# The first block of a two-layer hybrid kernel in another order, with half of a remainder pass on GpSimd

### What is the reference?

```python
shift, scale, gate = jnp.split((c @ w_ada + b_ada)[:, None, :], 3, axis=-1)
h = _layer_norm(x) * (1.0 + scale) + shift          # (1, 1024, 1024)
p = h @ w_in + b_in
...
u = centred_conv3(p_hy, conv_w, conv_b)
v, x1, x2 = jnp.split(u, 3, axis=-1)
filters = implicit_filters(S, ...)                   # sine network, then h @ w4, times exp(-t |delta|)
z = v
for o, gate_o in enumerate((x1, x2)):
    z = gate_o * (bidirectional_long_conv(z, filters[:, o, 0], filters[:, o, 1]) + filt_bias[o] * z)
y_hy = z * jax.nn.silu(g_hy)
```

### What was edited?

- `x_columns`: three of the second half's eight column groups go ahead of the transposes of the modulation, and ScalarE's list is put in another order: the first two decays go behind the rounding of h, `round_weights(0)` ahead of the second half's deviations, the sine of the third layer and `round_weights(1)` behind the last columns.
- The remainders of h's tokens 512 to 1023 are subtracted by GpSimd (four operations of 128x1024) and not by VectorE.
- Stage 0's filter rows are spread over both halves of `project(1)`; VectorE folds them in pairs as they come.
- Stage 1's rows come in the order 1, 3, 5, 7, 0, 4, 2, 6: four between the last four leaves of the filter transform before, four in `project(4)`; VectorE folds each as it comes.
- Half tiles of `project(5)` stand between `forward(3, ...)` leaves 3 and 4 and after leaf 7, half tiles of `project(13)` between `forward(6, ...)` leaves 1 and 2 and after leaf 7.

```diff
@@ -275,6 +275,12 @@
     spilled = nc.dram_tensor("filter_spectra", (2, P, 8 * CH), fp32, kind="Internal").ap()
     T_ALL = 16 + TILES
     X1, X2, GHY = 4, 8, 12
+    ROW_ORDER = (tuple(range(NT)), (1, 3, 5, 7, 0, 4, 2, 6))
+
+    def row_banks(stage, n):
+
+        b = 0 if stage and n < 4 else 4 + 2 * (n % 2)
+        return PS[:, b:b + 2, :]
 
     def spectrum(order, l):
         if order == 0:
@@ -306,7 +312,7 @@
         fn_mm, fn_arg, fn_sin = s("fn_mm"), s("fn_arg"), s("fn_sin")
         var, std, nmr_ready, norm_a = s("var"), s("std"), s("nmr"), s("norm_a")
         mod_done, mod_taken, col_done, modT_ready, gate_out, hyc_ready = s("mod_done"), s("mod_taken"), s("col"), s("modT"), s("gate_out"), s("hyc")
-        tr_done, xt_taken, hT_ready, h_hi, h_rest = s("tr"), s("xt"), s("hT"), s("h_hi"), s("h_rest")
+        tr_done, xt_taken, hT_ready, h_hi, h_rest, h_rest_late = s("tr"), s("xt"), s("hT"), s("h_hi"), s("h_rest"), s("h_rest_late")
         f_mm, dec_ready, f_ready, hl_ready, hs_mm, hs_ready = s("f_mm"), s("dec"), s("f_ready"), s("hl"), s("hs_mm"), s("hs")
         zl_ready, zs_mm, z_taken, prod, iv_mm, iv_ready, z1_ready = s("zl"), s("zs_mm"), s("z_taken"), s("prod"), s("iv_mm"), s("iv"), s("z1")
         w_hi, w_rest, proj_mm, p_ready, conv_done, t_done, row_ready = s("w_hi"), s("w_rest"), s("proj"), s("p"), s("conv"), s("t"), s("row")
@@ -411,6 +417,10 @@
             pool.wait_ge(mod_done, 4)
             load_chunk(4)
             load_chunk(5)
+            for c in range(4):
+                hi, lo = K.h_parts[c]
+                pool.wait_ge(h_hi, 5 + c)
+                nc.gpsimd.tensor_tensor(lo[:, :, 512:S], hT[:, 2 * c:2 * c + 2, 512:S], hi[:, :, 512:S].bitcast(fp32), ALU.subtract).then_inc(h_rest_late, 1)
             for T in range(2, 5):
                 rest(T)
             for n in range(2):
@@ -440,18 +450,27 @@
                     last = nc.tensor.matmul(PS[:, h, :], wf[0:n, layer, :], src[0:n, h * 512:(h + 1) * 512], start=True, stop=True)
                 last.then_inc(fn_mm, 1)
 
-            def filter_rows(stage, t):
-                g, a = 2 * stage, 1 - stage
-                if stage == 0 and t == 0:
+            def filter_rows(stage, n):
+                t, a, banks = ROW_ORDER[stage][n], 1 - stage, row_banks(stage, n)
+                if stage == 0 and n == 0:
                     pe.wait_ge(fn_sin, 3)
                     pe.wait_ge(xt_taken, 16)
                     pe.wait_ge(filt_in, 16 * 6)
-                bank_free(g, t)
+                if stage == 0:
+                    bank_free(0, n)
+                elif n == 0:
+                    pe.wait_ge(row_ready, 3)
+                elif n < 4:
+                    pe.wait_ge(f_ready, 8 + n)
+                elif n < 6:
+                    pe.wait_ge(hs_ready, 3 + n)
+                else:
+                    pe.wait_ge(f_ready, 7 + n)
                 for d in range(2):
-                    last = nc.tensor.matmul(PS[:, 4 + 2 * (t % 2) + d, :], h3[HD * d:HD * d + HD, t * P:(t + 1) * P], w4[a][HD * d:HD * d + HD, :],
+                    last = nc.tensor.matmul(banks[:, d, :], h3[HD * d:HD * d + HD, t * P:(t + 1) * P], w4[a][HD * d:HD * d + HD, :],
                                             start=True, stop=(d == 1 or t > 0))
                 if t == 0:
-                    last = nc.tensor.matmul(PS[:, 4, :], ident[0:1, :], bias_rows[a][0:1, :], start=False, stop=True)
+                    last = nc.tensor.matmul(banks[:, 0, :], ident[0:1, :], bias_rows[a][0:1, :], start=False, stop=True)
                 last.then_inc(f_mm, 1)
 
             def modulation(pair):
@@ -473,9 +492,10 @@
                         if k == KT - 1:
                             last.then_inc(mod_done, 1)
 
-            def x_columns(h):
+            def x_columns(first, last_one):
+                h = first // 8
                 pe.wait_ge(norm_a, 4 * (h + 1))
-                for n in range(8 * h, 8 * h + 8):
+                for n in range(first, last_one):
                     if n >= 3:
                         pe.wait_ge(xt_taken, n - 2)
                     for i in range(4):
@@ -517,29 +537,33 @@
                     last = nc.tensor.transpose(PS[:, 2 * (T % 2) + i // 4, i % 4 * P:(i % 4 + 1) * P], ub[:, i * P:(i + 1) * P], ident)
                 last.then_inc(t_done, 1)
 
-            def project(T, filter_stage=None):
-                pe.wait_ge(w_rest, T + 1)
-                if T == 0:
-                    pe.wait_ge(fn_arg, 3)
-                if T == 1:
-                    pe.wait_ge(mod_taken, 6)
-                if T >= 2:
-                    if T - 2 < X2:
-                        pe.wait_ge(row_ready, T - 1)
-                    elif T - 2 < GHY:
-                        pe.wait_ge(conv_done, T - 1)
-                    else:
-                        pe.wait_ge(p_ready, T - 1)
-                for h in range(2):
+            def project(T, halves=(0, 1), rows=()):
+                rows = dict(rows)
+                if 0 in halves:
+                    pe.wait_ge(w_rest, T + 1)
+                    if T == 0:
+                        pe.wait_ge(fn_arg, 3)
+                    if T == 1:
+                        pe.wait_ge(mod_taken, 6)
+                    if T == 4:
+                        pe.wait_ge(f_ready, 12)
+                    if T >= 2:
+                        if T - 2 < X2:
+                            pe.wait_ge(row_ready, T - 1)
+                        elif T - 2 < GHY:
+                            pe.wait_ge(conv_done, T - 1)
+                        else:
+                            pe.wait_ge(p_ready, T - 1)
+                for h in halves:
                     for k in range(KT):
                         if T == 0 and k % 2 == 0:
-                            pe.wait_ge(h_rest, 4 * h + k // 2 + 1)
+                            pe.wait_ge(h_rest_late if h else h_rest, k // 2 + 1)
                         if h == 1 and k == 4 and 1 <= T <= X2:
                             to_rows(T - 1)
                         last = split_product(nc, PS[:, 2 * (T % 2) + h, :], tuple(v[:, k * P:(k + 1) * P] for v in w_parts[T % 2]),
                                              tuple(v[:, k % 2, h * 512:(h + 1) * 512] for v in K.h_parts[k // 2]), k == 0, k == KT - 1)
-                        if filter_stage is not None and h == 0:
-                            filter_rows(filter_stage, k)
+                        if (h, k) in rows:
+                            filter_rows(*rows[h, k])
                     last.then_inc(proj_mm, 1)
 
             pe.wait_ge(row1_in, 16 * 16)
@@ -548,29 +572,35 @@
             network(0)
             network(1)
             modulation(0)
-            x_columns(0)
+            x_columns(0, 8)
             pe.wait_ge(row0_in, 16 * 3)
             nc.tensor.transpose(PS[:, 7, 0:128], rows[:, 0, :], ident).then_inc(rows_tr, 1)
             network(2)
             modulation(1)
+            x_columns(8, 11)
             pe.wait_ge(mod_taken, 4)
             for k in range(16):
                 e, c0 = k // 4 % 2, k // 8 * 512 + k % 4 * P
                 last = nc.tensor.matmul(PS[:, 2 + e, k:k + 1], mod[64 * e:64 * e + 1, c0:c0 + P], one[64 * e:64 * e + 1, 0:1], start=True, stop=True)
                 if k in (11, 15):
                     last.then_inc(col_done, 1)
-            x_columns(1)
+            x_columns(11, 16)
             project(0)
             modulation(2)
-            project(1, 0)
+            project(1, rows={(n // 4, n % 4 * 2 + 1): (0, n) for n in range(NT)})
             project(2)
             project(3)
             for l in range(8):
                 forward(1, l, 3, 5, hl_ready, hs_mm, 1)
-            project(4, 1)
-            for l in range(8):
+                if l >= 4:
+                    filter_rows(1, l - 4)
+            project(4, rows={(0, 2 * n + 1): (1, 4 + n) for n in range(4)})
+            for l in range(4):
                 forward(3, l, 3, 5, hl_ready, hs_mm, 1)
-            project(5)
+            project(5, halves=(0,))
+            for l in range(4, 8):
+                forward(3, l, 3, 5, hl_ready, hs_mm, 1)
+            project(5, halves=(1,))
             project(6)
             for l in range(8):
                 forward(4, l, 6, 3, zl_ready, zs_mm, 1)
@@ -578,9 +608,12 @@
                 inverse(0, l)
             for T in range(7, GHY + 1):
                 project(T)
-            for l in range(8):
+            for l in range(2):
                 forward(6, l, 6, 3, zl_ready, zs_mm, 3)
-            project(GHY + 1)
+            project(GHY + 1, halves=(0,))
+            for l in range(2, 8):
+                forward(6, l, 6, 3, zl_ready, zs_mm, 3)
+            project(GHY + 1, halves=(1,))
             for l in range(8):
                 inverse(1, l)
             for T in range(GHY + 2, T_ALL):
@@ -588,15 +621,16 @@
 
         @block.scalar
         def _(act):
-            def decays(stage, t):
-                if stage and t >= 2:
```

(95 more changed lines are left out.)

### What does the profiler show before the change?

How to read it: one execution, slowest core, us unless ns; L and a number is a source line. 1 busy time by engine, 2 the same in 40 slices (tenths; PEclk the granted TensorE clock), 3 DMA queues, 4 the chain that set the end, 5 groups by cost and what they waited for, 6 DMA issues and landing times. The chain is left out here.

```text
span 2204.7 us, 23522 instructions
## 1 busy us (share of the span) xinstructions
PE 2073.0 (94%) x9579; PEld 1540.1 (70%) x9579; DVE 1079.6 (49%) x1759; ACT 643.2 (29%) x1055; POOL 249.1 (11%) x133
## 2 busy tenths in 40 slices
PE   4797899999989999999999999999999989989997
PEld 1463446678867777777777788777767766879875
DVE  5685888956022232232322322699974335561345
ACT  3623212112223233333233421112224433340322
POOL 0110001102211112112111222000001100000000
PEclk9998899999999999999999999999999999999999
DMA  7312022211121111111111311522121210030100
GB/s 267 129 29 86 1 81 91 85 31 48 48 96 30 39 48 30 39 40 38 39 30 39 105 39 44 186 86 77 34 32 48 62 67 10 11 153 1 58 39 38
DMA packets 128083, 135.26 MB, mean 61 GB/s; under 512 B 14667, under 2 KB 107282, under 8 KB 126937
## 3 DMA queue, kind: packets, MB, share of 16 engines
q1 hardware_dynamic: 122683, 111.58, 16.0%
q0 software_dynamic: 5152, 22.15, 2.7%
q10 hardware_dynamic: 142, 0.03, 0.0%
HBM read 116.77 MB, written 15.80 MB: 60 GB/s over the span
## 5 line engine op out<-in xcount | busy, mean ns | idle before, releaser
L175 PE MATMUL banks<-h_hi,fr_w_rest 128*128 128x512 f32 x1152 | 466.0, 405 | 10.5 <-DVE h_rest L910 5.4
L176 PE MATMUL banks<-h_rest,fr_w_hi 128*128 128x512 f32 x1152 | 450.7, 391 | 0.0
L177 PE MATMUL banks<-h_hi,fr_w_hi 128*128 128x512 f32 x1152 | 450.3, 391 | 0.0
L175 PEld LDWEIGHTS banks<-h_hi,fr_w_rest 128*128 128x128 f32 x1152 | 217.0, 188 | 86.1 <-issue 35.3
L177 PEld LDWEIGHTS banks<-h_hi,fr_w_hi 128*128 128x128 f32 x1152 | 216.8, 188 | 47.1
L176 PEld LDWEIGHTS banks<-h_rest,fr_w_hi 128*128 128x128 f32 x1152 | 217.3, 189 | 42.1 <-issue 1.0
L1500 DVE COPY arena<-banks 128x768 f32<-128x768 f32 (+1 forms) x64 | 52.8, 825 | 372.0 <-PE banks L1261 372.0
L1181 POOL TENSOR_TENSOR fr_w_rest<-arena,fr_w_hi 128x1024 fp32r<-128x1024 f32 x45 | 107.6, 2390 | 530.9 <-ACT fr_w_hi L1344 530.9
L493 PE MATMUL banks<-arena 128*128 128x512 f32 x256 | 125.0, 646 | 35.8 <-issue 28.4
L1367 ACT ACTIVATE arena<-banks,arena 128x512 f32<-128x512 f32 x92 | 63.2, 687 | 261.5 <-PE banks L177 261.5
L769 DVE SCALAR_TENSOR_TENSOR arena<-arena 128x1024 f32<-128x1024 f32 (+5 forms) x108 | 131.1, 1214 | 3.7
(11 more groups left out here) (359 smaller groups left out, 3433.8 us busy)
## 6 DMA issues: line engine op xcount, KB each, us to landing
arena<-in_w_in SPq DMA_DIRECT2D x80, 512.0 KB, 3.8
arena<-in_w_ada POOLq DMA_DIRECT2D x6, 2048.0 KB, 18.8
arena<-in_w_out SPq DMA_DIRECT2D x10, 512.0 KB, 8.3
arena<-in_x SPq DMA_DIRECT2D x4, 1024.0 KB, 18.6
arena<-in_fwd SPq DMA_DIRECT2D x16, 256.0 KB, 4.9
filter_spectra<-arena POOLq DMA_DIRECT2D x2, 2048.0 KB, 6.6
arena<-in_inv SPq DMA_DIRECT2D x16, 256.0 KB, 2.6
arena<-filter_spectra SPq DMA_DIRECT2D x2, 2048.0 KB, 8.4
```

The lines of the kernel that those rows point to most:

```text
L175: nc.tensor.matmul(out, ll, rh, start=start, stop=False)
L176: nc.tensor.matmul(out, lh, rl, start=False, stop=False)
L177: return nc.tensor.matmul(out, lh, rh, start=False, stop=stop)
```

### How long did it take before?

| | before |
|---|---|
| device time, median of 3 | 2201.49 us |
| the profiled execution: its own time / its span | 2206.47 / 2204.7 us |
| TensorE matmuls busy, whole span | 2073.0 us (94%) |
| VectorE / ScalarE / GpSimd busy | 1079.6 (49%) / 643.2 (29%) / 249.1 us (11%) |
| TensorE busy, 0 to 100 us | 61.0 us |
| TensorE busy, 200 to 225 us, granted clock | 6.97 us, 0.68 |
| TensorE busy, 450 to 600 us | 149.98 us |
| w_ada chunk, 2048 KB, issue to landing (median) | 18.8 us |

### Faster or slower?

Run time went down by 1.2%.

The changed kernel takes 2176.03 us (median of 4 runs, 2173.21 to 2176.38), the kernel before in the same comparison 2200.7 us (2199.31 to 2203.45): a ratio of 0.9884, 95% interval 0.9866 to 0.9901. It is faster by 24.7 us; 36 were forecast.

The account below looks back on a forecast made before the run. Behind 450 us TensorE is never idle for long, so only the first 450 us count: 10 + 17 + 6 - 2.5 gives 31 us, plus 5, together 36 of 2201.5. Predicted 2165 us, range 2156 to 2179.

Parts of the forecast that it names:

- the first filter's two waits with the clock: First filter transform: row-by-row folds recover TensorE's waits of 2.79 and 2.89 us and the cold clock, about 10 us.
- The leaves are ready as project(3) ends: First filter transform: row-by-row folds have leaves ready then, and those after leaf 3 in time; about 10 us back.
- The 19.91 us wait shrinks to about 3 us: Before the second filter's leaves: its fold mostly disappears from behind project(4), gaining 17 us.
- Half tiles cover waits, 6 and 5 us: project(5)'s covers the later leaves' wait, some 6 us with clock; the last signal transform's fills 4.74 us, worth 5.
- The start loses 2.5 us: First stretch: late w_ada chunks land near 92 us, delaying the gate's modulation; GpSimd's remainders end earlier; 2.5 us lost.
- The strongest way to a slower time: VectorE lags, TensorE waits in project(1) and project(4), GpSimd holds project(0): near 2210 us; slower overall given 0.02.

### Why the direction and range were right and the sum too large

**The main cause.** The kernel is 24.7 us faster (2200.7 to 2176.0 us) mainly because VectorE folds the filters' rows as they come, while TensorE still multiplies; before, it folded each filter in one piece behind its last row, and TensorE stood still for the end of it, above all for 19.91 us ahead of the leaves of the filter that is made second ("the second filter" below). The largest part that was measured alone is the second filter: with its rows and its fold put back alone, the kernel took 2188.5 us, 12.4 more, and TensorE's wait ahead of that filter's leaves was 19.91 us again, where the changed kernel has 4.08. The two half tiles of projections together were worth 9.6 us in the median. What the first filter's rows bring was not measured alone.

**Balance.** Take the second profile of the kernel before (2201.14 us, close to its timed runs) beside the one after. In the table, minus is earlier.

| stretch | forecast | measured |
|---|---|---|
| until project(1) starts | +2.5 us | 98.64 to 100.14 us: +1.5 |
| project(1) to project(3) | 0 | 46.9 to 52.5 us: +5.6 |
| from there until the second filter's leaves start | -27 | 81.8 to 56.3 us: -25.5 |
| from there until the first multiply | -6 | 64.0 to 59.6 us: -4.4 |
| from there until the last signal transform | 0 | 127.2 to 128.4 us: +1.2 |
| that transform and project(13) | -5 | 41.7 to 39.3 us: -2.4 |
| sum | -35.5, rounded to -36 | 460.27 to 436.11 us: -24.2 |

The -27 was 10 us for the first filter's two waits with the clock and 17 for the second filter. With the second filter alone put back the stretch took 70.6 us, so the first filter brought about 11 us and the second about 14.

The measured time lies 3 us inside the slow end of the range, 2156 to 2179 us: the misses below mostly add up to one side, and it was the width of the range that took them in.

**Point by point.**

- "The leaves are ready as project(3) ends": they were, and the two waits went, but project(3) itself ended 5.6 us later. This is the step that failed. VectorE's list had convolve(1) and convolve(2), its convolutions of projected tiles, behind new folds, and TensorE's transposes of projected rows wait for them: 1.87 and 1.91 us, and the granted clock of 139 to 152.7 us was 0.88 where the same work before had 1.00. I had checked that VectorE's folds fit between rows, not who else waits behind them. With the two convolutions moved ahead of folds, both waits went and the kernel took 2168.8 us, 7.3 less than the changed one. The order alone did not make the waits: just ahead of the one convolution and at the start of the other, VectorE also lost 2.07 us beside a subtraction on GpSimd (a step of 3.30 and not 1.23 us, an addition of 2.23 and not 0.16). In the kernel with h's remainders back on VectorE, which has the same list from there on, the first such loss and its wait were there (3.35 and 1.92 us), the addition took 0.16 us, and the second wait was gone. So the folds left the convolutions hardly any slack, and a loss beside GpSimd became a wait.
- The 19.91 us wait shrinks to about 3 us: right in kind, 4.08 us measured. But the change adds a wait that I had at nothing: TensorE stood idle for 1.43 us ahead of project(4), until 186.56 us, which fits the semaphore on the fourth row among the leaves (VectorE had taken it at 186.47 us). With the second filter's rows put back, that wait was not there.
- Half tiles cover waits, 6 and 5 us: the first was near (4.4 us measured), the second too large. I read the wait of 4.74 us from one profile that took 2206.47 us, while the timed runs took 2201. In a second profile of the same kernel the wait was 0.24 us. With both projections whole, the changed kernel took 2180 us in two runs and 2190 in two others; with half tiles its four runs lie within 3.2 us. So, as far as two profiles and these pairs of times show, the half tile takes out a wait that comes in some executions only, and is worth 2.4 us against an execution that lacks it.
- The start loses 2.5 us: 1.5 measured, but by another way than told. The w_ada chunks left 1.5 us later and not 4.5, and had landed by 88 us all the same: the DMA share is 0.63 from 86 to 88 us and 0.00 from 88 to 90, and it was 0.69 and 0.00 in the first profile of the kernel before. What held project(0) until 90.77 us was GpSimd. I had its four subtractions done in time at 2.4 us each. They took that, but TensorE used a step's operands in 1.4 us, so it waited 4.5 us in all. The remainders on GpSimd, alone in the kernel before, made it slower (2205.0 us, ratio 1.0025, 1.0014 to 1.0035), and project(0) ended 3.5 us later.
- The strongest way to a slower time, VectorE falling behind with a fold after each row, did happen in part: not at the banks of the rows but at the two transposes, for 5.6 us with the clock. GpSimd's subtractions did hold project(0), for the 4.5 us above.

What is left open: the 1.2 us between the first multiply and the last signal transform was not traced to a cause, and the first of the two waits at the transposes was seen only together with a loss beside GpSimd, so what the order alone costs there is not shown.

**VectorE and GpSimd together.** The points on the transposes, the second half tile and the start share one mechanism. The traces show that VectorE stands still while GpSimd's subtraction runs, if its own operation takes two inputs from SBUF or is the modulation: a two-element addition takes 2.24 us and not 0.16 beside a subtraction of 2.50 us, a fold's step 3.30 and not 1.23 us, six modulations 6.91 and not 3.0 us. A product on VectorE with one input in PSUM that began at 402.99 us, inside a subtraction from 402.06 to 404.44, took its usual 0.68 us; the next operation, with both inputs in SBUF, took 1.28 and not 0.69. The Trainium skill, "SBUF — State Buffer", section "Who interferes with whom", says this of the first kind: an instruction of VectorE with two SBUF inputs contends with one of GpSimd that reads SBUF, the contention is an exclusive lock on the shared ports, and the order of issue decides who is blocked. These traces agree, 2.24 us against 0.16. The Trainium skill, "GPSIMD Engine Reference", section 4.1 "Engine selection", puts GpSimd at about twice VectorE's time for an elementwise operation with two inputs; here it is 2.42 us against 1.22.

### What carries over to other kernels?

When a block of work on a helper engine is cut up and spread, ask of each thing that now stands behind a piece who waits for it, and put what TensorE waits for first: here two lines moved in VectorE's list were worth 6 to 7 us, about a quarter of what the whole change brought. A wait read from one profile is only as typical as that profile: set its time beside the timed runs, and where it lies above them, profile again before the wait goes into a sum. Work moved from VectorE to GpSimd did not run beside it for free here: the subtractions took twice as long and stopped VectorE meanwhile. Such a move pays only where neither is waited for.

### What did the runs show of the hardware that was not expected?

- Whether a 2.5 us subtraction on GpSimd starts a few tenths of a microsecond before or after a 0.16 us addition on VectorE goes with about 5 us of the whole kernel before (2206.47 us against 2201.14). In the kernel with whole projections the runs lie 10 us apart (2190.4 and 2180.4), and the slow one that was profiled has the collision: VectorE is 2.1 us late, meets the next subtraction too, for 2.1 us more, and TensorE, which then has no work, waits 4.7 us and runs slower for a while behind it (four leaves in 16.63 us, against 13.89 where nothing was waited for). From the start of that last signal transform to the transform back it took 46.8 us there, 46.6 in the first profile of the kernel before and 41.7 in its second, which has no collision; so the collision is about 5 of the 10 us, and the other 5 were not traced.
- In the changed kernel two waits of 1.9 us on TensorE came with a granted clock of 0.88 over 139 to 152.7 us, which is another 1.6 us (13.7 us x 0.12). That does not follow each time: with the second filter's rows put back, the same two waits (1.86 and 1.92 us) came with a granted clock of 1.00, and the first leaves started 1.7 us earlier.
